# Unread 256-column matmuls between the small products of a recurrent chain

### What is the reference?

```python
for i in range(DEPTH):                                   # DEPTH = 2
    proj = rms_norm(h, mix_norm_g[i], NORM_EPS) @ w_in[i]
    o_a = rwkv7_time_mix(p_a, ...)                       # p_a, p_b, p_c: column ranges of proj
    o_b = diff_attention(p_b, ...)
    o_c = short_conv(p_c, sc_conv_w[i])
    h = h + jnp.concatenate([o_a, o_b, o_c], axis=-1) @ w_out[i]
    hn = rms_norm(h, ffn_norm_g[i], NORM_EPS)
    h = h + (swiglu(hn, ...) if i % 2 == 0 else moe_swiglu(hn, ...))

def step(S, inp):                                        # inside rwkv7_time_mix, one token
    r_t, w_t, k_t, v_t, a_t, b_t = inp
    sa = jnp.einsum('bhvk,bhk->bhv', S, a_t)
    S = S * w_t[:, :, None, :] + sa[..., None] * b_t[:, :, None, :] + v_t[..., None] * k_t[:, :, None, :]
    return S, jnp.einsum('bhvk,bhk->bhv', S, r_t)
```

### Which lines change?

A tile of fp32r, `warm_r`, is filled once from the constants. `keep_clock(4)` issues four matmuls of 128x128 by 256 columns on it, into the last 256 columns of bank 7, which nothing reads. It is called in `half` (six times per tile) and twice in each step of `chain` but the last. Per layer that is 18 + 17 calls, or 140 matmuls. `chain` also waits once for the last `half` to be read, and the memory kept for software DMA descriptors is cut to make room for the tile.

```diff
+        warm_r = sb("warm_r", [P, 2 * P], F32R)
...
+            act.wait_ge(S.consts_in, 16)
+            act.activation(warm_r[:], cst[:, 0:2 * P], ACT.Copy).then_inc(S.warm_set, 1)
...
+            def keep_clock(k):
+
+                for _ in range(k):
+                    mm(ps[:, 7, 2 * P:4 * P], warm_r[:, 0:P], warm_r[:], start=True, stop=True, skip_group_check=True)
...
                     pe.wait_ge(S.mat_ev, (3 + HALVES) * g + 3 + k)
+                    keep_clock(4)
                     for p in range(2):
                         ins = mm(ps[0:n, 7, P * p:P * p + n], x[64 * q:64 * q + 64, p, t0:t0 + n],
...
             def chain(l):
                 pe.wait_ge(S.wt_act, 6 * l + 6)
+                pe.wait_ge(S.mat_ev, 3 * (3 + HALVES) * (l + 1))
                 for c in range(NCHUNK):
                     i, r, n = c // 4, CH * (c % 4), min(CH, T - CH * c)
+                    keep_clock(4)
                     if c:
                         pe.wait_ge(S.st_ready, 8 * l + c)
...
+                    keep_clock(4)
                     pe.wait_ge(S.u_ready, NCHUNK * l + c + 1)
...
             def rwkv(l):
+                pe.wait_ge(S.warm_set, 1)
...
-    nc = _bacc.Bacc("TRN2", target_bir_lowering=False, num_devices=1)
+    nc = _bacc.Bacc("TRN2", target_bir_lowering=False, num_devices=1, dynamic_dma_scratch_size=8192)
```

More of the change, by code:

```diff
@@ L316, in build @@
             "consts_in", "params_act", "params_pool", "x_in", "lora_w_in", "out_stored", "router_in",
-            "eps_set", "pads_zero", "vcol_mm", "vcol_ready", "vhalf_ready", "dve_chain", "pool_chain",
+            "eps_set", "warm_set", "pads_zero", "vcol_mm", "vcol_ready", "vhalf_ready", "dve_chain", "pool_chain",
             "x_mm", "h_ready", "sq_ready", "nsum_mm", "root_ready", "kk_max", "rs_ready", "hn_ready",
```

### Where does the old version spend its time?

The page is one execution under the profiler, slowest core; times in us unless marked ns, Lnnn a source line. Parts: engine busy times, 40 slices in busy tenths (PEclk is TensorE's granted clock), DMA queues, the critical chain, the costliest instruction groups (busy, mean ns, idle before and its releaser), DMA issues.

```text
span 1653.9 us, 27643 instructions
## 1 busy us (share of the span) xinstructions
PE 1546.4 (94%) x11077; PEld 1381.2 (84%) x11077; DVE 1082.8 (65%) x1273; ACT 845.9 (51%) x910; POOL 49.5 (3%) x43
## 2 busy tenths in 40 slices
PE   6998779899998998779899999999999999999998
PEld 5997547799998987547798897988979899798996
DVE  4554442454534565442388888888888888888887
ACT  3442221343433443221277676676767767677675
POOL 1013000000000004000000000000000000000000
PEclk9997756999999998856899999999999999999999
DMA  7530000655426430000798998989989899898993
GB/s 241 162 107 0 1 1 1 220 166 176 177 77 182 140 128 0 2 0 1 229 291 313 349 376 297 348 325 348 380 294 351 323 348 383 290 354 318 348 387 123
DMA packets 273982, 353.89 MB, mean 214 GB/s; under 512 B 6936, under 2 KB 247920, under 8 KB 273792
## 3 DMA queue, kind: packets, MB, share of 16 engines
q1 hardware_dynamic: 272096, 352.65, 63.5%
q10 hardware_dynamic: 1568, 0.34, 0.1%
q0 software_dynamic: 256, 0.01, 0.0%
HBM read 351.92 MB, written 1.05 MB: 213 GB/s over the span
## 4 chain that ended last, share of the span: by engine, by line
PE 87%; DVE 8%; ACT 2%; issue 2%; DMA 1%; DVEq 0%; SPq 0%; ACTq 0%
PE ps L1711 65%; PE ps L1354 5%; PE ps L1435 3%; PE ps L1638 2%; PE ps L1640 1%; PE ps L1399 1%; PE ps L1876 1%; PE ps L1660 1%; DVE w_lo L1149 1%; PE ps L1444 1%; DVE hnT L865 1%; PE ps L1652 1%; DVE arena L1116 1%; PE ps L1889 1%; ACT wp_hi L560 1%
## 5 line engine op out<-in xcount | busy, mean ns | idle before, releaser
L1149 DVE TENSOR_TENSOR w_lo<-ring_small,w_hi 128x2048 fp32r<-128x2048 f32 x191 | 437.5, 2291 | 123.7 <-ACT w_hi L709 119.0
L709 ACT ACTIVATE w_hi<-ring_small 128x2048 fp32r<-128x2048 f32 x191 | 365.9, 1917 | 187.2 <-PE ps L1711 187.2
L1711 PE MATMUL ps<-w_hi,xm_hi 128*96 128x256 f32 x1408 | 400.6, 285 | 1.3 <-DVE hT L1337 1.3
L1711 PE MATMUL ps<-w_hi,xm_lo 128*96 128x256 f32 x1408 | 394.9, 281 | 0.0
L1711 PE MATMUL ps<-w_lo,xm_hi 128*96 128x256 f32 x1408 | 393.4, 279 | 0.0
L1149 DVE TENSOR_TENSOR w_lo<-arena,w_hi 128x2048 fp32r<-128x2048 f32 x109 | 249.9, 2293 | 49.5 <-ACT w_hi L709 45.4
L709 ACT ACTIVATE w_hi<-arena 128x2048 fp32r<-128x2048 f32 x109 | 209.6, 1923 | 98.1 <-PE ps L1711 98.1
L1711 PEld LDWEIGHTS ps<-w_hi,xm_hi 128*96 128x96 f32 x1408 | 228.4, 162 | 2.9 <-issue 2.9
L1711 PEld LDWEIGHTS ps<-w_hi,xm_lo 128*96 128x96 f32 x1408 | 228.7, 162 | 0.0
L1711 PEld LDWEIGHTS ps<-w_lo,xm_hi 128*96 128x96 f32 x1408 | 227.9, 162 | 0.0
L1711 PE MATMUL ps<-w_hi,hm_hi 128*96 128x512 f32 x352 | 139.3, 396 | 0.0
(11 more groups left out here) (261 smaller groups left out, 2341.2 us busy)
## 6 DMA issues: line engine op xcount, KB each, us to landing
ring_small<-in_moe_w_gate SPq DMA_DIRECT2D x58, 1024.0 KB, 9.0
ring_small<-in_moe_w_up SPq DMA_DIRECT2D x57, 1024.0 KB, 9.3
ring_small<-in_moe_w_down SPq DMA_DIRECT2D x48, 1024.0 KB, 7.6
arena<-in_moe_w_down SPq DMA_DIRECT2D x40, 1024.0 KB, 8.8
arena<-in_moe_w_up SPq DMA_DIRECT2D x32, 1024.0 KB, 9.9
arena<-in_moe_w_gate SPq DMA_DIRECT2D x32, 1024.0 KB, 9.6
ring_small<-in_w_in SPq DMA_DIRECT2D x24, 1024.0 KB, 5.6
ring_small<-in_ffn_w_gate SPq DMA_DIRECT2D x11, 1024.0 KB, 5.5
```

The costliest lines, as they stand in the source:

```text
L709: act.activation(w_hi[:, g % PARTS, :], slot(slot_no), ACT.Copy).then_inc(S.hi_ready, 1)
L1149: dve.tensor_tensor(w_lo[:, g % PARTS, :], slot(slot_no), w_hi[:, g % PARTS, :], ALU.subtract).then_inc(S.lo_ready, 1)
L1711: ins = mm(out, lhs[a], rhs[b], start=first and k == 0, stop=last and k == 2)
```

### How long did it take before?

| | |
|---|---|
| measured, median of three | 1651.95 us (1650.84 to 1656.86) |
| the profiled execution's span | 1653.9 us |
| TensorE busy with matmuls | 1546.4 us (94%) |
| VectorE busy | 1082.8 us (65%) |
| ScalarE busy | 845.9 us (51%) |
| TensorE's share of the chain that ended last | 87% |
| granted clock, by fortieths of the span | `9997756999999998856899999999999999999999` |
| TensorE busy, by fortieths of the span | `6998779899999998779899999999999999999998` |

### What was predicted before the run?

TensorE was taken to bound the kernel in and after the mixers. The clock's 52 us saved, less 8 us for stretches that stay low and 23 us of fillers, gave 21 us saved, or 1631 us, range 1606 to 1676 us.

### What happened to the run time?

The edit cost 2.8% of the run time.

The kernel after the change took 1704.15 us (median of four runs, 1700.0 to 1707.31) against 1654.4 us before it on the same chip, a ratio of 1.0282 with a 95% interval of 1.0237 to 1.0328. The forecast was 1631 us, with a range of 1606 to 1676 us.

A forecast was written before the change was run, and what follows sets the result against it.

The forecast's parts named there:

- Where the time is decided: In and after each layer's mixer: TensorE is the busy engine, so whatever the mixer saves or loses reaches the end whole.
- Four fillers at these places would hold the clock up: In both mixers: fillers bring back TensorE's full clock, 26 us saved per layer, 52 us in two layers.
- 52 us for work at full clock: In both mixers: some 65 us of work per layer shrinks by a ratio of 0.6, saving 26 us a layer.
- 8 for stretches that stay low: In the mixers: 8 us taken off the saving, since waits do not shrink and some gaps remain.
- the 44 us: In both mixers: the clock's saving of 52 us less the 8 us for stretches that stay low.
- the forecast's 85 us a layer at the lower level: In each layer, around the mixer: about 85 us at the 1.2 GHz level, which fillers could bring back.
- The fillers' price: In TensorE's order in the mixers: 280 fillers at 0.125 us each, about 35 us.
- A third hidden in waits: In the mixers: a third of the fillers' 35 us is hidden in TensorE's waits, which leaves 23 us.
- The way to the other side: In the mixers: clock not held, 280 fillers at 0.25 us, two thirds on the path, about 1698 us; slower 0.26.

### Why was the prediction wrong?

The main cause: the 280 fillers stand in TensorE's own order between products that it has to do anyway. They make their 70 places 56.6 us longer (from the start of the product ahead to the start of the product behind, against the kernel before), 39.6 us of it at groups that ran at the lower clock. Everything else in the mixers is 6.1 us shorter, 3.6 us of waits and 2.5 us of products, so the mixers grow by 50.5 us, and with them the kernel. With all of the change kept but the fillers left out, the kernel took 1657.87 us against 1658.43.

- **Where the time is decided: right.** The forecast said that TensorE bounds the kernel in and after the mixers, so a loss or gain there reaches the end whole. The mixers lost 50.5 us in the profiles, and the medians differ by 49.8.
- **Four fillers at these places would hold the clock up: wrong, and this is the step that failed.** The sum credited 52 us for work at full clock and took off 8 for stretches that stay low. The mean clock over the mixers stayed at 0.68 (0.66 and 0.69 before), 0.50 through 205 to 285 us in layer 0, and the products outside the fillers' places took only 2.5 us less in place of the 44 us. Even that is no more than one execution differs from another: with the fillers left out, one mixer was 2.0 us longer than before the change and the other 2.0 us shorter. The prize itself was there, and larger than the forecast's 85 us a layer at the lower level, since a mean share of 0.66 over 156.38 us and of 0.69 over 150.76 us makes about 106 and 93 us at 0.50, an estimate from these rows: with four fillers at each place and twelve more ahead of each of the attention's transposes the clock averaged 0.84 and 0.91, and everything outside the fillers' places was 42.3 us shorter.
- **The fillers' price: right at full clock, too low because most ran at the lower.** It was taken from a dense stream at full clock, 0.125 us each, 35 us in all. At full clock a group of four made its place 0.47 us longer (1.98 to 2.45 us), 0.12 us a filler; at the lower clock 1.15 us (0.53 to 1.68). Of the 70 groups 27 ran at full clock and added 14.3 us, 39 at the lower and added 39.6, and four across a change of it and added 2.7. With eight fillers in place of four, the product behind a group started 2.01 us after it at the lower clock in place of 1.15, so one more filler costs (2.01 - 1.15) / 4 = 0.215 us. The Trainium skill, "TensorE: Matmul & The Clock Gate", section "Back-to-back issue gap", puts the spacing of matmuls by themselves in the cold state at the columns divided by 1.2 GHz, an estimate of 213 ns for 256 columns; the measured 0.215 us agrees.
- **A third hidden in waits: too much.** A third of 35 us is 12 us; the time without a matmul fell by 6.3 us. TensorE had 27.4 us without a matmul in each mixer before, and 21.3 of them lay ahead of the attention's transposes, where no filler was put; after the change that wait was 19.9 us. Of a layer's 35 groups, 18 are issued behind the wait of their product, and the 17 of the chain stand ahead of waits that were 1.3 us in layer 0. With twelve fillers ahead of each transpose in place of the change's, the wait there was 2.2 us, the time without a matmul fell by 36.9 us over both layers, and the kernel took 1645.62 us, a ratio of 0.9906.
- **The way to the other side: its mechanism was the right one.** It was told as 1698 us, from four fillers that do not hold the clock up and 70 us of them with two thirds on the path, 47 us; 1704.15 us came, with mixers 50.5 us longer. That the number is so near is partly luck: the 70 us were too much, since the places grew by 56.6 us and absorbed 2.7 us of waits besides, and the third taken as hidden was too much as well. The forecast's error was to give this way the smaller chance: no row of the kernel before showed that four fillers at these places would raise the share, and the sum took it for granted.

What stays open is what lifts the clock. Amount does: with eight fillers in place of four at the change's places it was 0.77 in place of 0.68. Place and the length of a group changed together: at about 140 fillers a layer the clock was 0.68 with groups of four between the products and 0.75 with groups of twelve in the waits; at about 280, 0.77 with groups of eight between the products and 0.84 to 0.91 with half of the fillers in groups of twelve in the waits. No run put groups of twelve elsewhere, and none changed the work of a filler alone, for instance its columns.

### What carries over to other kernels?

Work that is added only to keep TensorE's clock up has a price in TensorE's order at the lower clock first, and a return only if the granted share rises; read both from the rows of the stretch before counting on either. Put such work ahead of the wait where the engine really stands idle, since there much of it is free even if the clock does not move: of the twelve groups that ran there at the lower clock, each 2.8 us from its start to the next product, 1.1 us each remained as added time, and of the twelve at full clock nearly nothing. About as many fillers cost 2.8% between the products and gained 0.9% ahead of the attention's waits. With fillers at both places the clock was largely restored, but in the profiled execution their places grew by 45.5 us while everything else lost 42.3 us, so the clock's return no more than paid for them.

### What did the runs show of the hardware that was not expected?

A TensorE that is busy by its records all the time can stay at the 1.2 GHz level. With the fillers in the waits it had a matmul running for 20.00 of 20.00 us between 220 and 240 us, groups of twelve fillers of 2.9 us each among small products, and its granted share was 0.50. With fillers at both places the share was 0.51 between 200 and 220 us, again with 20.00 of 20.00 us busy, and in the change itself 0.50 at 270 to 280 us with 10.00 of 10.00. In the kernel with the fillers in the waits it was 1.00 at 170 to 190 us, with 9.77 and 9.93 us of 10 busy. The ends of matmul records are modelled, so a busy share of 1 is not TensorE at its peak; here it is no guide to the clock, and the granted share has to be read itself.

The Trainium skill, "TensorE: Matmul & The Clock Gate", section "What's actually happening", says that the throttled state is the default and that activity releases it. The trace of the change agrees as far as the share goes from 0.50 at 270 to 280 us to 1.00 at 290 to 300 us in a stretch with at least 9.70 us of 10 busy; the stretches above show that small products with fillers among them were not always enough.
